# Hybrid decoder layer on eight cores: split first loads, other buffer placement, half-sized FFN weight transfers, fewer GpSimd passes, a planner that knows when GpSimd holds VectorE up

## The chip, the cores and the metric

One Trainium2 chip with 8 NeuronCores. Every core runs the same program on its own share of the batch: one prompt sequence of 2048 tokens (16 tiles of 128 tokens) and 16 sample sequences of 8 tokens (one tile of 128). Weights are read by each core from HBM. Nothing is exchanged between cores. The time is the device time of the slowest core, in microseconds.

## The reference, cut to what matters

```python
a = rmsnorm(h, norm_mix)
u, vg, q, k, vm, o, zi, zf = jnp.split(a @ w_in, SPLITS, axis=-1)   # 1024 -> 3080
u = gelu(u); vg = layernorm(gelu(vg), g, b)
y_gm = u * (tril(W_s) @ vg + b_s)               # per head, chunks of 128 positions
# mLSTM, chunks of 128, state C (128x128), n, m carried from chunk to chunk
D = b[..., :, None] - b[..., None, :] + ig[..., None, :]            # causal
m_t = max(g, max(D)); w_intra = exp(D - m_t)
s = (q k^T) * w_intra
num = s v + w_inter * (q C);  den = sum(s) + w_inter * (q n)
h_ml = num / max(|den|, exp(-m_t))
C = dec * C + sum_s w_end[s] k[s] v[s]^T        # w_end = exp(D_last - m_new)
h = h + concat(y_gm, sigmoid(o) * rmsnorm(h_ml)) @ w_out
h = h + square(relu(rmsnorm(h) @ w_up)) @ w_down                    # 1024 -> 4096 -> 1024
h = h + sigmoid(rmsnorm(h) @ w_g) * (p @ w_p);  y = rmsnorm(h)
```

## The kernel before

The 17 tiles go in nine groups of two (the sample tile is a group by itself) through the mixing layer, then all 17 through the FFN in four quarters of 1024 hidden columns, and then through the embedding stage C.

Per group `gi` the mixing layer has stages, whose names are the planner's tags: **N** (RMSNorm; the rows are squared and scaled on ScalarE, transposed on TensorE, multiplied by the gain on VectorE into `AT`), **U** and **V** (projections for the gMLP, GELU, LayerNorm, the mix with `WM` and the bias), **P** (the gates' projection and those with w_o, w_m, w_q, w_k), **G** (the gate rows: scans, differences and a bf16 split of the row maximum on 4 partitions of `ROWX`, `ROWL`, `R3`, all on VectorE, then two small fp32 transposes and matmuls) and **M** (the mLSTM chunk and the output projection with `WOUT`). **B** is the FFN, `BN` its norms, `SU` the update of the sample states.

The program is not written in the order in which it runs. Every operation is first recorded with a cost, its reads and its writes; `Plan.due` gives it a rank by its group, and `Plan.schedule` then plays the engines forward with these costs, taking for each engine the operation that could start first, by rank among those that could. The order that comes out is fixed for each engine, and each engine works through its own in that order, waiting on semaphores. Where the plan expects TensorE to be idle, `o.fill` puts in matmuls with no use (`pb<-IDB,ONEB`, 128x512), so that its clock stays up. All operations are emitted from one line, so the profile's rows have one line number (L252, L276 for DMAs) and are told apart by names and shapes: `AR` is the one SBUF arena, `pb` PSUM, `CPK` the constants, `SMALL` per-tile scalars.

DMAs issued by GpSimd (POOL) carry the input rows of the first groups and all weights, converting fp32 to bf16; SyncE's carry the rest. Each engine's DMAs start in its order. The FFN weights lie where the mixing weights were: `w_up0` over w_u and w_v, `w_down0` over w_m and w_o, `w_up1` over w_q and w_k, `w_down1` over w_out, so each can be fetched only when the last group has used what lies there. The first FFN tiles' inputs `A2T[0]` and `GT[0]` lie over `VN`, `XH`, `GROW`, `BROW` and `WM` of stage V.

In stage M each tile has on GpSimd: mask plus gate column (`big`), the values times w_end (`vw`), the state times its decay, and a cast of the state; in stage V the gain and the bias of the LayerNorm.

## Time and profile before

| | |
|---|---|
| median of 3 runs | 948.75 us (947.06 to 1102.32) |
| the profiled execution | 947.8 us |
| span of its slowest core (6) | 946.0 us |
| spans of the eight cores | 937.6 to 946.0 us |
| TensorE busy on core 6 | 898.7 us |
| VectorE, ScalarE, GpSimd busy | 569.1, 400.3, 256.3 us |
| mixing layer, then FFN, then stage C | about 0 to 355, to 770, to 946 us |

The span runs from the first to the last instruction of a core; 1.8 us lie around it in the profiled execution. Busy time of TensorE holds the matmuls without use as well.

### The profile page before, as it was taken

To read this page: it belongs to the slowest core of one execution; us is meant where nothing else is said; L and a number is where in the kernel's file an instruction comes from. 1 tells how busy PE (TensorE), PEld (TensorE's weight loads), DVE (VectorE), ACT (ScalarE), POOL (GpSimd) and SP (SyncE) were. 2 spreads that over 40 slices of the span, in tenths; PEclk is the share of its full clock that TensorE was granted. 3 is DMA by queue.
4 is the path that set the end of the run, shared out by engine and by line. 5 is a ranking of instruction groups with operands and counts; after the bars stand their busy time and mean duration, and the time that the engine had idled before them with its cause. 6 is when DMAs were issued, how large, how long until landed. Compare 5 with 4: busy or idle time off the path is not lost.

```text
span 946.0 us, 17404 instructions; the slowest of 8 cores (937.6 to 946.0 us)
## 1 busy us (share of the span) xinstructions
PE 898.7 (95%) x5953; PEld 539.9 (57%) x6022; DVE 569.1 (60%) x1064; ACT 400.3 (42%) x743; POOL 256.3 (27%) x353
## 2 busy tenths in 40 slices
PE   7888999999999979899999999999999999999995
PEld 3566676767667655455555555555555555545552
DVE  3777675865987587455444555555444456656665
ACT  2756557648564555343112221112211426436443
POOL 3455363534745453010000000110000103213222
PEclk9989999999999989999999999999999999999998
DMA  8992322043000699700047111591003402102112
GB/s 182 219 157 46 102 90 91 13 114 66 2 2 1 101 174 217 156 1 1 1 63 116 45 45 45 99 169 58 1 6 45 90 7 85 50 34 85 45 45 89
DMA packets 24807, 70.01 MB, mean 74 GB/s; under 512 B 2044, under 2 KB 4240, under 8 KB 22928
## 3 DMA queue, kind: packets, MB, share of 16 engines
q0 software_dynamic: 13456, 34.61, 22.5%
q1 hardware_dynamic: 11264, 34.29, 10.4%
q8 instruction: 49, 0.80, 0.3%
q14 instruction: 38, 0.31, 0.1%
HBM read 80.65 MB, written 18.12 MB: 104 GB/s over the span
## 4 chain that ended last, share of the span: by engine, by line
PE 81%; DVE 8%; DMA 4%; issue 3%; ACT 2%; POOL 1%; DVEq 0%; POOLq 0%; ACTq 0%
PE pb L252 81%; DVE AR L252 7%; DMA AR<-w_down 4%; ACT AR L252 2%; POOL SMALL L252 1%; DVE SMALL L252 1%; ACT L252 0%; DVEq L235 0%; DVE MPREV L252 0%; DVE CPK L252 0%; POOL AR L276 0%; POOLq L283 0%; POOLq L235 0%; ACTq L235 0%; POOL AR L252 0%
## 5 line engine op out<-in xcount | busy, mean ns | idle before, releaser
L252 PE MATMUL pb<-AR 128*128 128x512 bf16 (+5 forms) x5156 | 840.1, 321 | 23.7 <-DVE AR L252 14.2
L252 PEld LDWEIGHTS pb<-AR 128*128 128x128 bf16 (+1 forms) x5218 | 486.1, 99 | 351.0 <-issue 33.4
L252 ACT ACTIVATE AR<-pb 128x384 f32<-128x384 f32 (+7 forms) x376 | 177.7, 489 | 394.8 <-PE pb L252 309.7
L252 DVE TENSOR_TENSOR AR<-AR,pb 128x512 f32<-128x512 f32 (+3 forms) x226 | 132.7, 591 | 160.8 <-PE pb L252 159.6
L252 DVE TENSOR_TENSOR AR<-AR 128x384 bf16<-128x384 f32 (+7 forms) x254 | 144.4, 571 | 93.9 <-ACT AR L252 91.2
L252 ACT ACTIVATE AR<-AR 128x1024 bf16<-128x1024 f32 (+4 forms) x120 | 99.6, 835 | 67.7 <-DVE AR L252 36.0
L252 POOL TENSOR_SCALAR SMALL<-SMALL 128x1 f32<-128x1 f32 x85 | 28.4, 334 | 236.4 <-ACT AR L252 209.4
L252 POOL TENSOR_TENSOR AR<-AR 128x516 bf16<-128x516 bf16 (+3 forms) x68 | 80.8, 1199 | 34.1 <-ACT AR L252 26.0
L252 ACT ACTIVATE AR<-AR,SMALL 128x1024 bf16<-128x1024 f32 (+1 forms) x68 | 71.6, 1060 | 35.2 <-POOL SMALL L252 21.3
L252 POOL TENSOR_TENSOR SMALL<-SMALL,NEGH 128x1 f32<-128x1 f32 (+1 forms) x102 | 71.2, 702 | 34.3 <-DVE SMALL L252 16.7
L252 DVE TENSOR_TENSOR AR<-pb,CPK 128x1024 bf16<-128x1024 bf16 (+1 forms) x52 | 62.0, 1199 | 28.7 <-PE pb L252 28.5
L252 DVE TENSOR_TENSOR AR<-pb,AR 128x512 bf16<-128x512 f32 (+2 forms) x85 | 46.9, 579 | 22.6 <-PE pb L252 20.2
L252 POOL CAST AR<-AR 128x256 bf16<-128x256 f32 (+1 forms) x33 | 18.2, 552 | 127.8 <-PE pb L252 92.9
L252 PE MATMUL pb<-IDB,AR 128*128 128x128 bf16 x578 | 46.1, 219 | 3.9 <-DVE AR L252 2.5
L252 PEld LDWEIGHTS pb<-IDB,AR 128*128 128x128 bf16 x578 | 38.3, 98 | 15.5 <-issue 6.4
L252 POOL TENSOR_TENSOR AR<-KTOKS,CPK 128x1024 bf16<-128x1024 bf16 x8 | 15.3, 1914 | 116.2 <-PE pb L252 116.2
L252 DVE SCALAR_TENSOR_TENSOR AR<-AR,pb 128x512 f32<-128x512 f32 (+1 forms) x51 | 34.1, 682 | 17.8 <-PE pb L252 10.3
L252 PE MATMUL pb<-IDB,ONEB 128*128 128x512 bf16 x124 | 30.7, 401 | 6.6 <-DVE CPK L252 6.6
L252 ACT ACT_TABLE_LOAD x24 | 30.8, 1283 | 12.6 <-DMA AR<-xp 9.7
L252 DVE SCALAR_TENSOR_TENSOR AR<-AR,SMALL 128x1024 f32<-128x1024 f32 x17 | 22.1, 1301 | 11.8 <-POOL SMALL L252 11.6
L252 DVE SCALAR_TENSOR_TENSOR AR<-AR 128x1024 f32<-128x1024 f32 (+2 forms) x26 | 26.2, 1009 | 0.8
L252 ACT ACTIVATE AR<-pb,AR 128x129 f32<-128x129 f32 (+1 forms) x68 | 20.0, 368 | 12.7 <-PE pb L252 12.6
(67 smaller groups left out, 229.8 us busy)
## 6 DMA issues: line engine op xcount, KB each, us to landing
AR<-w_up POOLq DMA_DIRECT2D x4, 2048.0 KB, 19.7
AR<-w_down POOLq DMA_DIRECT2D x4, 2048.0 KB, 28.5
y_p<-AR SPq DMA_DIRECT2D x16, 512.0 KB, 2.6
AR<-xp POOLq DMA_DIRECT2D x4, 1024.0 KB, 18.3
hscr<-AR SPq DMA_DIRECT2D x8, 512.0 KB, 2.7
AR<-xp SPq DMA_DIRECT2D x4, 1024.0 KB, 8.0
AR<-hscr SPq DMA_DIRECT2D x8, 512.0 KB, 15.0
AR<-sC SPq DMA_DIRECT2D x8, 512.0 KB, 4.5
```

The costliest lines, as they stand in the source:

```text
L252: ins = getattr(e, name)(**kw)
```

## The change

- **First loads.** The constants come in two parts, the first two input tiles and w_u in two halves each (`w_u2`); `rpk` and `wsT` (the gMLP row constants and mixing matrices) and the third group's rows are now issued in the first block, ahead of w_v and w_m, rather than after the first norms. A first ScalarE instruction on `ONEB` comes at the start.
- **Buffers.** `CSB`, `QTD`, `AT[1]`, `AT[2]`, `UT[1]` and `QCSS` lie at the low end of the arena, where `A2T[0]`, `A2T[1]` and `GT[0]` come to lie.
- **FFN weights** come in halves (`load_q`), each half with its own wait.
- **GpSimd** loses three passes per tile: the mask is added to the PSUM rows by VectorE and the gate column becomes the bias of the exponential, which is now four ScalarE instructions of 128 columns and not one of 512; w_end multiplies the keys while VectorE copies them out of PSUM; the LayerNorm bias and the position bias become one matmul with 9 rows per head (`BL`, `BSR`), built once by `thirds`.
- **Planner.** `o.lock` marks GpSimd passes of more than 16 elements and the VectorE operations that have two full SBUF inputs or are a copy or tensor_scalar within SBUF; such a VectorE operation is planned no earlier than the end of the GpSimd pass. Fills are counted differently at the start (`WARM`, `COLD`), and transfer rates are changed. `P.move` adds offsets to ranks from the table `MOVES`, which is empty.

```diff
+        o.lock = eng == "pool" and not dma and _nelem(writes[0]) > 16
+        if eng == "dve" and not dma:
+            full = [a for a in reads if _nelem(a) == _nelem(writes[0]) and not isinstance(a, V)]
+            o.lock = len(full) > 1 or (len(full) == 1 and not isinstance(writes[0], V)
+                                       and calls[0][0] in ("tensor_copy", "tensor_scalar"))
...
+                    if o.lock and e == "dve":
+                        s = max(s, port - 0.13)
...
-                spare = s - free[e] - 0.9 - (4.0 if late is not None and late.dma else 0.0)
-                o.fill = int(spare / FILL) if spare > 2 * FILL else 0
+                cold = free[e] == 0.0
+                spare = s - max(free[e], WARM) - 0.9 - (4.0 if late is not None and late.dma else 0.0)
+                o.fill = int(spare / (COLD if cold else FILL)) if spare > 2 * FILL else 0
...
+                if o.lock and e == "pool":
+                    port = o.fin
+                    dirty.add("dve")
...
+        WU2 = [WIN["u"][:, 4 * i:4 * i + 4, :].rearrange("p a n -> p (a n)").rearrange("p (k n) -> p k n", k=8) for i in range(2)]
+
+        def win(nm, hp):
+            if nm == "u":
+                return WU2[hp], 0
+            return WIN[nm], hp * 256
...
+        NAT = 4
+        AT, UT = [None] * NAT, [None] * NAT
+        CSB = [A.bf(8 * 128, ("p (j e) -> p j e", dict(j=8))) for _ in range(2)]
+        QTD = [A.bf(8 * 128, ("p (j t) -> p j t", dict(j=8))) for _ in range(2)]
+        AT[1] = A.bf(8 * 256, k8(8))
+        AT[2] = A.bf(8 * 256, k8(8))
+        UT[1] = A.bf(4 * 256, h4)
+        QCSS = A.f32(4 * 129, h4)
+        UT[2] = A.bf(4 * 256, h4)
         VN = [A.f32(512) for _ in range(2)]
         XH = [A.bf(512) for _ in range(2)]
         GROW = A.f32(512)
         BROW = A.f32(512)
         WM = A.bf(2 * 512, ("p (y h t) -> p y h t", dict(y=2, h=4)))
         BSR = A.bf(2 * 512, ("p (y t) -> p y t", dict(y=2)))
-        NAT = 4
-        AT = [A.bf(8 * 256, k8(8)) for _ in range(NAT)]
+        BL = A.bf(512)
+        AT[3] = A.bf(8 * 256, k8(8))
+        AT[0] = A.bf(8 * 256, k8(8))
+        UT[3] = A.bf(4 * 256, h4)
+        UT[0] = A.bf(4 * 256, h4)
...
-        QCSS = A.f32(4 * 129, h4)
-        VW = [A.bf(4 * 130, h4)[:, :, 0:129] for _ in range(2)]
         KTOK = [A.bf(512, h4) for _ in range(2)]
-        CSB = [A.bf(8 * 128, ("p (j e) -> p j e", dict(j=8))) for _ in range(2)]
-        QTD = [A.bf(8 * 128, ("p (j t) -> p j t", dict(j=8))) for _ in range(2)]
...
-        A2T = [R.bf(8 * 384, g3)]
+        A2T = [R.bf(8 * 384, g3) for _ in range(2)]
         GT = [R.bf(8 * 384, g3)]
         RL = [R.f32(384) for _ in range(2)]
-        A2T += [R.bf(8 * 384, g3) for _ in range(2)]
+        A2T += [R.bf(8 * 384, g3)]
         GT.append(R.bf(8 * 384, g3))
...
         P.tag = "start"
-        dma(CPK[:], cpk, eng="pool")
-        load_x(GROUPS[0], eng="pool")
-        load_win("u")
         memset("dve", ONEB[:], 1.0)
-        memset("dve", BSR, 0.0)
-        memset("dve", ONEF, 1.0)
-        cp("dve", IDB[:], IDF)
-        memset("pool", NEGH[:], -0.5)
+        dma(CPK[:, 0:192], cpk[:, 0:192], eng="pool")
+        load_x(GROUPS[0], eng="pool", one=True)
+        for i in range(2):
+            dma(WU2[i].rearrange("p k n -> p (k n)"), w_u2[i], eng="pool")
+        dma(CPK[:, 192:512], cpk[:, 192:512], eng="pool")
+        row_load()
+        ws_load(0, BIG[0], "pool")
         load_x(GROUPS[1], eng="pool")
         load_win("v")
+        load_x(GROUPS[2], eng="pool")
...
+        cp("dve", IDB[:], IDF)
...
+        def thirds(p, out, mcol):
+            q = QTD[0].rearrange("p j t -> p (j t)")
+            c1, r1, c2 = q[0:9, 0:512], QCSS.rearrange("p h e -> p (h e)")[0:9, 0:512], q[0:9, 512:1024]
+            cp("dve", c1, p)
+            tt("dve", r1, p, c1, ALU.subtract)
+            cp("dve", c2, r1)
+            tt("dve", r1, r1, c2, ALU.subtract)
+            ts("dve", r1, r1, CPK[0:9, mcol + 2:mcol + 3], ALU.mult)
+            stt("dve", r1, c2, CPK[0:9, mcol + 1:mcol + 2], r1, ALU.mult, ALU.add)
+            stt("dve", out, c1, CPK[0:9, mcol:mcol + 1], r1, ALU.mult, ALU.add)
+
+        def bias_rows(ty, row):
+            p = ps("M")
+            mmx([(p[0:9, :], SELB[:, 0:9], WM[:, ty].rearrange("p h t -> p (h t)"), True, False),
+                 (p[0:9, :], SEL1[0:1, 0:9], row, False, True)])
+            thirds(p[0:9, :], BSR[0:9, ty, :], 61)
+
+        def bias_cols():
+            p = ps("M")
+            mmx([(p[0:9, :], SEL1[0:1, 16:25], rp[:, 512:1024], True, False)] +
+                [(p[0:9, h * 128:(h + 1) * 128], SEL1[0:1, 0:9], ONEF[0:1, :], False, h == 3) for h in range(4)])
+            thirds(p[0:9, :], BL[0:9, :], 58)
+        def mix_consts(ty, t0, m01):
             ts("dve", m01, MSK[:, ty, :], -1.0, ALU.is_ge)
             tt("dve", WM[:, ty], t0, m01.unsqueeze(1).to_broadcast([128, 4, 128]), ALU.mult)
...
-                tt("pool", vn, vn, GROW, ALU.mult)
                 xh = XH[t["n"] % 2]
-                tt("pool", xh, vn, BROW, ALU.add)
+                tt("pool", xh, vn, GROW, ALU.mult)
...
-                mmx([(pmf, ONEB[:], BSR[:, ty, :], True, False)] +
-                    [(pm[:, h, :], xh[:, h * 128:(h + 1) * 128], WM[:, ty, h, :], False, h == 3) for h in range(4)])
+                hs_ = [slice(h * 128, (h + 1) * 128) for h in range(4)]
+                mmx([(pm[:, h, :], xh[:, hs_[h]], WM[:, ty, h, :], True, False) if k_ == 0 else
+                     (pm[:, h, :], BL[0:9, hs_[h]], BSR[0:9, ty, hs_[h]], False, True)
+                     for h in range(4) for k_ in range(2)])
...
-                tt("pool", big, MSK[:, ty, :].unsqueeze(1).to_broadcast([128, 4, 128]),
-                   aat[:, j, :].unsqueeze(2).to_broadcast([128, 4, 128]), ALU.add)
                 pk = psb("M")
                 trs([(pk[:, h * 128:(h + 1) * 128], kt[:, h, tk], IDB[:]) for h in range(4)])
-                cp("dve", ktok, pk[:, 0:512].rearrange("p (h d) -> p h d", h=4))
-                vw = VW[n % 2] if ty == 0 else VWS[:, :, 0:129]
-                tt("pool", vw, va, wend.unsqueeze(2).to_broadcast([128, 4, 129]), ALU.mult)
+                tt("dve", ktok, pk[:, 0:512].rearrange("p (h d) -> p h d", h=4),
+                   wend.unsqueeze(2).to_broadcast([128, 4, 128]), ALU.mult)
                 pc = ps("M").rearrange("p (h t) -> p h t", h=4)
                 mmx([(pc[:, h, :], OH[:, h, :], r3[:, tk], True, True) for h in range(4)])
-                tt("dve", big, pc, big, ALU.add)
-                act(big, big, AF.Exp)
+                tt("dve", big, pc, MSK[:, ty, :].unsqueeze(1).to_broadcast([128, 4, 128]), ALU.add)
+                for h in range(4):
+                    act(big[:, h, :], big[:, h, :], AF.Exp, bias=aat[:, j, h:h + 1])
...
-                        mmx([(pair(pu, b)[:, i, :], ktok[:, 2 * b + i, :], vw[:, 2 * b + i, :], True, True)
+                        mmx([(pair(pu, b)[:, i, :], ktok[:, 2 * b + i, :], va[:, 2 * b + i, :], True, True)
...
-            dma(WU[qd % 2], w_up[qd], eng="pool", after=af)
-            dma(WD[qd % 2], w_down[qd], eng="pool")
+            for w_, s_ in ((WU, w_up), (WD, w_down)):
+                for hf in range(2):
+                    dma(w_[qd % 2][:, hf * 4:hf * 4 + 4, :], s_[qd][:, hf * 4:hf * 4 + 4, :], eng="pool", after=af)
...
-                row_consts(nops[0][:1])
-                mix_consts(0, BIG[0], BIG[1][:, 0, :], nops[0][:1], "pool")
-                load_x(GROUPS[2], nops[0][:1], "pool")
+                row_consts()
+                bias_cols()
+                mix_consts(0, BIG[0], BIG[1][:, 0, :])
+                bias_rows(0, rp[:, 1024:1536])
                 load_win("m", after=nops[0][1:])
                 load_x(GROUPS[3], nops[0][1:], "pool")
```

The table of rates per transfer size, the matrix of selectors in `cpk` (columns 58 to 63) and the renamed loads are left out above. At four places the order of the instructions changes.

TensorE, the opening of the program; `IDB,ONEB` are the matmuls without use, `IDB,AR 128x128` the transposes of a group's rows, `AR 128x256` the projections with w_u, `AR 64x256` the gates. Before:

```order
1 L252 MATMUL pb<-IDB,ONEB 128x512 x58
2 L252 MATMUL pb<-IDB,AR 128x128 x16
3 L252 MATMUL pb<-IDB,ONEB 128x512 x5
4 L252 MATMUL pb<-AR 64x256 x8
5 L252 MATMUL pb<-AR 128x256 x32
6 L252 MATMUL pb<-IDB,ONEB 128x512 x3
```

After:

```order
1 L252 MATMUL pb<-IDB,ONEB 128x512 x20
2 L252 MATMUL pb<-IDB,AR 128x128 x16
3 L252 MATMUL pb<-IDB,ONEB 128x512 x6
4 L252 MATMUL pb<-AR 128x256 x8
5 L252 MATMUL pb<-AR 9x512
6 L252 MATMUL pb<-AR 9x128 x4
7 L252 MATMUL pb<-AR 64x256 x8
8 L252 MATMUL pb<-AR 128x512 x2
9 L252 MATMUL pb<-AR 128x256 x16
10 L252 MATMUL pb<-AR 9x512 x2
11 L252 MATMUL pb<-AR 128x256 x8
```

The matmuls without use ahead of the first transposes are 20, not 58, and 6, not 5, behind them. The 9-row matmuls of the bias and the gates now stand between the projections with w_u.

TensorE, the rows that follow; eight `AR 128x512` are one tile with w_v or w_m, `CPK,AR` the small transposes of the gate rows. Before:

```order
7 L252 MATMUL pb<-IDB,AR 128x128 x16
8 L252 MATMUL pb<-AR 128x512 x18
9 L252 MATMUL pb<-AR 64x256 x8
10 L252 MATMUL pb<-AR 128x256 x32
11 L252 MATMUL pb<-AR 128x512 x8
12 L252 MATMUL pb<-CPK,AR 128x128 x2
13 L252 MATMUL pb<-AR 128x512 x8
```

After:

```order
12 L252 MATMUL pb<-IDB,AR 128x128 x16
13 L252 MATMUL pb<-AR 128x512 x8
14 L252 MATMUL pb<-IDB,ONEB 128x512 x16
15 L252 MATMUL pb<-IDB,AR 128x128 x16
16 L252 MATMUL pb<-CPK,AR 128x128 x2
17 L252 MATMUL pb<-AR 128x512 x16
18 L252 MATMUL pb<-AR 128x8
```

Before, the second group's transposes are followed by both tiles with w_v (and two matmuls of the row constants), then by its gates and its projections with w_u, and only then by the first tile with w_m. Now one tile with w_v is followed by 16 matmuls without use, the third group's transposes and the gate rows, and then by the second tile with w_v and the first with w_m (128x512 x16).

GpSimd, the opening: the DMAs that it issues, each under the name of its source, behind those of `cpk`, `xp` (the first group) and `w_u`. Before:

```order
8 L252 MEMSET NEGH 128x8
9 L276 DMA AR<-xp 128x2048
10 L276 DMA AR<-w_v 128x4096
11 L252 MEMSET AR 128x1024 x2
12 L252 TENSOR_SCALAR SMALL<-SMALL 128x1
13 L252 TENSOR_TENSOR SMALL<-SMALL,NEGH 128x1
14 L252 TENSOR_SCALAR SMALL<-SMALL 128x1
15 L252 TENSOR_TENSOR SMALL<-SMALL,NEGH 128x1
16 L276 DMA AR<-wsT 128x512
17 L276 DMA AR<-rpk 1x16x128
18 L276 DMA AR<-w_m 128x4096
19 L276 DMA AR<-xp 128x2048 x2
```

After:

```order
8 L276 DMA CPK<-cpk 128x320
9 L276 DMA AR<-rpk 1x16x128
10 L276 DMA AR<-wsT 128x512
11 L276 DMA AR<-xp 128x2048
12 L276 DMA AR<-w_v 128x4096
13 L276 DMA AR<-xp 128x2048
14 L252 TENSOR_SCALAR SMALL<-SMALL 128x1
15 L252 TENSOR_TENSOR SMALL<-SMALL,NEGH 128x1
16 L252 TENSOR_SCALAR SMALL<-SMALL 128x1
17 L252 TENSOR_TENSOR SMALL<-SMALL,NEGH 128x1
18 L276 DMA AR<-w_m 128x4096
19 L276 DMA AR<-xp 128x2048
```

`rpk` and `wsT` stand ahead of w_v, not behind the first norms, and the third group's rows ahead of w_m.

GpSimd, end of the mixing layer: the FFN weight DMAs among the passes of the last prompt group and the sample group (`w_up` in row 168 is `w_up1`; `w_up0` was issued shortly before). Before:

```order
167 L252 TENSOR_TENSOR AR<-AR 128x512 x5
168 L276 DMA AR<-w_up 128x8x1024
169 L252 TENSOR_TENSOR AR<-CPK,AR 128x512 x2
170 L252 TENSOR_TENSOR AR<-AR 128x4x129
171 L252 TENSOR_TENSOR AR<-AR 128x516
172 L252 TENSOR_TENSOR AR<-AR 128x4x129
173 L252 CAST AR<-AR 128x4x129
174 L252 TENSOR_TENSOR AR<-AR 128x516
175 L276 DMA AR<-w_down 128x8x1024
```

After:

```order
140 L252 TENSOR_TENSOR AR<-AR 128x512 x4
141 L276 DMA AR<-w_up 128x4x1024
142 L252 TENSOR_TENSOR AR<-AR 128x516
143 L276 DMA AR<-w_up 128x4x1024
144 L276 DMA AR<-w_down 128x4x1024
145 L252 CAST AR<-AR 128x4x129
146 L252 TENSOR_TENSOR AR<-AR 128x516
147 L276 DMA AR<-w_down 128x4x1024
```

The five 128x512 passes are four, the two with the mask (`CPK,AR`) and the two of 128x4x129 by w_end are gone, and each weight is two DMAs of 4 of its 8 slices. The first half of `w_down0` stands directly behind the second of `w_up1`.

## Rows read from the trace of the kernel before

**Rows 1.** Page, part 1, core 6: busy us, share, instructions.

```profile
PE 898.7 (95%) x5953; PEld 539.9 (57%) x6022; DVE 569.1 (60%) x1064; ACT 400.3 (42%) x743; POOL 256.3 (27%) x353
```

**Rows 2.** Windows of 25 us, busy us by engine, granted clock, DMA share, GB/s.

```profile
50.00:75.00 25.00, 23.13 (x194) 17.78 (x195) 16.75 (x33) 16.46 (x32) 13.34 (x20) 0.89 0.80 129
325.00:350.00 25.00, 20.65 (x172) 15.98 (x172) 19.70 (x39) 13.03 (x30) 9.48 (x12) 0.86 0.91 167
475.00:500.00 25.00, 24.95 (x156) 15.07 (x155) 10.63 (x19) 5.54 (x13) 1.84 (x2) 1.00 0.56 81
```

**Rows 3.** Timeline, first 43 us: start, us, engine, instruction [idle before <-releaser].

```profile
6.60 15.00 PE L252 MATMUL pb<-IDB,ONEB 128*128 128x512 bf16 x58 [6.60 <-DVE CPK L252]
...
9.74 1.28 ACT L252 ACT_TABLE_LOAD   x1 [9.74 <-DMA AR<-xp]
...
13.37 2.19 ACT L252 ACTIVATE AR<-AR,SMALL 128x1024 bf16<-128x1024 f32 x2
...
24.66 4.63 PE L252 MATMUL pb<-AR 128*64 128x256 bf16 x40 [1.08 <-DVE AR L252]
...
31.44 11.93 PE L252 MATMUL pb<-AR 128*128 128x512 bf16 x66
```

**Rows 4.** DMA issues, then GpSimd timeline: KB each, us from issue to landing.

```profile
AR<-w_v POOLq DMA_DIRECT2D x1, 1024.0 KB, 22.3
AR<-w_m POOLq DMA_DIRECT2D x1, 1024.0 KB, 17.4
...
3.96 0.56 POOL L276 DMA_DIRECT2D AR<-w_v  x1
...
16.20 0.57 POOL L276 DMA_DIRECT2D AR<-w_m  x1
```

**Rows 5.** Waits of TensorE from 25 to 320 us: total us, times, longest.

```profile
PE pb L252 <- DVE AR L252: 10.7, 13, 2.0
PE pb L252 <- ACT AR L252: 1.5, 3, 0.9
```

**Rows 6.** Timeline 330 to 351 us; the last line from the TensorE timeline.

```profile
330.86 5.67 DVE L252 TENSOR_TENSOR AR<-AR 4x256 bf16<-4x256 f32 x1
...
333.21 3.05 POOL L252 TENSOR_TENSOR AR<-AR 128x516 bf16<-128x516 bf16 x3
...
336.68 0.59 PE L252 MATMUL pb<-AR 128*128 128x128 bf16 x4 [4.29 <-DVE AR L252]
...
346.45 4.69 PE L252 MATMUL pb<-IDB,ONEB 128*128 128x512 bf16 x21
```

**Rows 7.** DMA issues of FFN weights, their GpSimd issues, TensorE behind them.

```profile
AR<-w_up POOLq DMA_DIRECT2D x1, 2048.0 KB, 19.2
AR<-w_down POOLq DMA_DIRECT2D x1, 2048.0 KB, 36.6
...
312.83 0.98 POOL L276 DMA_DIRECT2D AR<-w_up  x1 [2.45 <-PE pb L252]
...
330.21 0.97 POOL L276 DMA_DIRECT2D AR<-w_up  x1 [7.71 <-PE pb L252]
...
345.00 0.94 POOL L276 DMA_DIRECT2D AR<-w_down  x1 [0.43 <-PE pb L252]
...
382.02 18.11 PE L252 MATMUL pb<-AR 128*128 128x512 bf16 x95 [3.46 <-DMA AR<-w_down]
```

**Rows 8.** Groups by form: count | busy us, mean ns | idle before.

```profile
L252 DVE TENSOR_TENSOR AR<-pb,CPK 128x1024 bf16<-128x1024 bf16 x51 | 61.8, 1218 | 28.1 <-PE pb L252 27.8
...
L252 ACT ACTIVATE AR<-AR 128x512 f32<-128x512 f32 x34 | 21.1, 630 | 16.7 <-DVE AR L252 14.9 <-DVE SMALL L252 1.7
...
L252 ACT ACTIVATE AR<-pb,AR 128x129 f32<-128x129 f32 x64 | 18.5, 369 | 11.8 <-PE pb L252 11.8
L252 POOL TENSOR_TENSOR AR<-CPK,AR 128x512 f32<-128x512 f32 x17 | 18.2, 1090 | 18.7 <-DVE AR L252 18.7
...
L252 DVE COPY AR<-pb 128x512 bf16<-128x512 bf16 x16 | 6.7, 423 | 10.4 <-PE pb L252 10.0 <-issue 0.3
```

86 lines of the change are left out of this document (56 added, 30 removed).

## The prediction, made before the changed kernel ran

> **What bounds the kernel.** I read the page's first part, then windows, then TensorE's timeline where its clock or busy time is low. TensorE is busy 95% of the span and no other engine reaches 61% [rows 1]. In the FFN it is busy 24.95 of 25 us at full granted clock [rows 2], so nothing that the change does there can show: what can be won is time that TensorE loses elsewhere. I find four such places. It begins its first projection only at 24.66 us, after 58 matmuls without use that run from 6.60 to 21.60 [rows 3]. From 25 to 320 us it waits 10.7 us in 13 waits for VectorE and 1.5 us for ScalarE [rows 5], and the granted clock there is below full, 0.89 in one window [rows 2]. At the end of the mixing layer it waits 4.29 us for VectorE, runs 21 matmuls without use in 4.69 us [rows 6], and has a clock of 0.86 [rows 2]. Last, its first matmul with w_down waits 3.46 us for the transfer, until 382.02 us [rows 7]. From there to the end it does the same work before and after. So the question is when the first w_down matmul starts.
>
> **The opening: 10 us earlier at first, nothing kept.** ScalarE has scaled the first two tiles at 13.37 + 2.19 = 15.56 us [rows 3], while the 58 matmuls end at 21.60; those above 20 are pure delay. The table load (1.28 us at 9.74, [rows 3]) moves ahead of the data, and the first tile can start when half the input is there. So the transposes run near 13.2 us and the first w_u matmul near 15 us, not 25, if the first half of w_u has landed by then (it is second in the queue): 10 us.
>
> But what follows waits for transfers. w_v is issued at 3.96 us and lands 22.3 us later, at 26.3 us [rows 4]. Before, TensorE wants it at 31.44 us [rows 3], so nobody waits; after, it is wanted near 21 and lands at about 27 (`rpk` and `wsT` stand ahead of it). The 9-row matmuls that build the bias, three of 512 fp32 columns, are in no row; I bound them by 0.2 us (the bf16 ones without use, 4.69/21) and by 1 us each, and they lie in this wait, so they count 0; without the wait they would cost up to 3 us. Then comes the order. After the first tile with w_v stand 16 matmuls without use and the transposes of the third group, whose input is now behind w_v. w_m was issued at 16.20 and landed at 33.6 [rows 4]; its place in the queue is now taken by that 1 MB of input. From w_v's 26.3 to w_m's 33.6, 1 MB and its small company take some 3.5 to 7 us, so the input lands near 30.5, and w_m near 36.8. ScalarE passes over each tile's rows twice, 2.19 us for a pass over two [rows 3], so 4.4 us, so these transposes run near 35 to 36 us, the second tile with w_v at 36.4 and the first w_m matmul near 38.2. Before, w_m's are the last eight of the 66 matmuls from 31.44 to 43.37 [rows 3], from about 41.5 us. That is 3.3 us earlier, but 40 matmuls that had been done by then (second group's gates and w_u, 4.6 us by the row at 24.66, [rows 3]) are still to do, and 1.4 us of the third group's transposes are done in advance. −3.3 + 4.6 − 1.4 = 0. I take **0 us**, ends −3 and +3: the head start is swallowed because TensorE stands in a fixed order behind a transfer and a norm that the planner times otherwise.
>
> **GpSimd's passes and their neighbours: −9 us.** Gone per tile are the mask pass (1.09 us, 17 of them, [rows 8]), one of w_end and one of the LayerNorm's bias, about 51 passes. None is on TensorE's path by itself. What they do is hold VectorE: a 4x256 operation on VectorE lasts 5.67 us, and ends just after a row of GpSimd passes that ends at 333.21 + 3.05 = 336.26 [rows 6]. I count half of the 12.2 us of waits [rows 5] as such stalls or queueing behind them, −6.1. The 18 matmuls without use that stand between 40 and 320 us cost 18 × 0.22 = 4 us and are gone; they fill gaps, so half is won, −2. The clock: 23.13 busy us at 0.89 lose 2.5 us [rows 2]; half comes back, −1.3. Added on VectorE: the copy of the keys (0.42 us, [rows 8]) becomes a multiplication, at half of 1.22 us [rows 8] plus little, 0.7 us: 16 × 0.25 = 4 us on an engine with room. Added on ScalarE: four exponentials of 128 columns with a bias column; the nearest row is 128x129 with a pointer, 369 ns [rows 8], so 4 × 0.37 = 1.48 against 0.63, +0.85 us per tile; floor 0, because the four can overlap. The mask is added where an addition already stood, 0. Of these 17 × 0.85 = 14 us little is on the path, since a second tile's projections lie beside it; I charge +0.5. The sum is −6.1 − 2 − 1.3 + 0.5 = **−9 us**. Ends: −4 if the waits only move to the next engine, −14 if all waits for VectorE go.
>
> **The transition and the FFN weights: −13.5 us in all at the first w_down matmul.** The row of stalls goes: VectorE's 5.67-us operation gets no run of five passes before it, and the buffers under the first FFN tiles die early, so that the norms' transposes need not wait. Counting the 4.29 us wait, some 2 us of half clock and some 2 of the useless matmuls, TensorE could be at its first w_down matmul at 382.0 − 3.5 − 9 − 8 = 361.5 us. But the weights decide. Before, `w_up0` is issued at 312.83, when the last matmul with w_v frees its place, `w_up1` at 330.21, and `w_down0` at 345.00 and landed 36.6 us later, 381.6 [rows 7]. From the first issue to the last landing are 68.8 us of transfers in which the queue shares its bandwidth with the sample states and spilled rows (DMA 91% busy, [rows 2]). Halves move the first issue forward: half of `w_up0` lies over w_u alone, which the last group frees about 5.5 us earlier. `w_down0`'s first half stands directly behind `w_up1`. The same bytes are moved. So the chain ends at 312.8 − 9 − 5.5 + 68.8 = 367.1 us if the queue never runs dry, and up to 3 us later if it does (`w_up1` still waits for the last group's keys, some 22 us after the first issue, and one w_up takes 19.2, [rows 7]). I take the middle, 368.6: 13.4 us earlier than 382.0. The wait for w_down thus grows from 3.5 to about 7 us. Behind it 0.9 us of sample work stands that had stood before it.
>
> From w_v's landing to w_m's, 7.3 us, lie 1024 KB of w_m and at least as much input [rows 4], and 2048 KB of w_up take 19.2 us [rows 7]: the smaller transfers show no price of their own, and I set none. The Trainium skill, page "DMA: Bandwidth & Descriptors", section "Anatomy of one DMA — SWDGE (gpsimd) path", gives each transfer about 2.0 us beside the time of its bytes, which speaks against the halves. As an estimate from that page, three more transfers ahead of the first w_down matmul would bring it some 6 us later, to about 375.
>
> **The sum.** 946.0 − 13.4 + 0.9 = 933.5 us span, + 1.8 around it (947.8 against 946.0) = 935.3. The profiled run lies 0.95 us under the median of 948.75, so 936.3 for a median; I say **936 us**. Its own range: the opening's ±3, the middle's −5 to +5 and the bubble's ±1.5 give 929 to 942.
>
> **Rivals.**
> (1) *The head start stays.* If the third group's norm and w_m arrive earlier than I count, 6 to 10 us of the opening reach the end, the weights' chain starts that much sooner too. 936 − 9 = 927. For it: the useless matmuls above 20 are sheer delay; against it: 26.3 us for w_v in any case.
> (2) *The weights' chain is no shorter.* If half transfers cost more, or GpSimd's queue issues the later halves late, or the chain before had been paced by sharing that now meets the earlier start, the first w_down matmul comes only some 6 us earlier: 943. For it: DMA 91% busy in this stretch [rows 2]. The page's figure above would end near here too.
> (3) *The transfers do not bind.* Half a w_down is enough to begin with, and TensorE goes on when it is ready, at 361.5: 936 − 7 = 929. For it: the sample states could be moved in time; against it: w_down waited already before.
> (4) *Slower.* The four exponentials stand in series with everything that a tile needs after them. ScalarE is at 16.46 of 25 us in the mixing layer [rows 2]; if the exponentials, the earlier scalings and the PSUM copies take it over some 20 us, TensorE waits for it in each tile: 17 × 0.85 = 14.5 us more on the path, plus the queueing behind a busy engine, up to as much again. With the −9 turned to +14.5 and more, and the chain of weights behind it, 958. It decides where ScalarE exceeds 20 of 25 us between 75 and 325 us.
> That the change does not do what it says: the planner's order with half the useless matmuls gone might only replace them by waits at half clock; that is the upper end of my own range, 942.
>
> **Chances.** Own forecast 0.40, (2) 0.20, (3) 0.18, (1) 0.15, (4) 0.07. For 8 in 10 the range takes in (1), (2) and (3) to their larger part: 922 to 947; below 922 the opening and the transfers both would have to give all, above 947 lies (4). No change that a measurement can tell is within 2%, 929.8 to 967.7 us. Below 929.8 lie (1), over half of (3) and the low edge of the first, 0.28; above 967.7 a small part of (4), 0.03; the rest 0.69.
>
> **What would show it.** The first 128x256 matmul near 15 us, the first with w_m near 38, and between them a wait of 5 us or more of TensorE for a transfer or for ScalarE: else (1). VectorE without an operation of 5 us near 320, and waits of TensorE for VectorE from 25 to 310 us near 6, not 12: else the middle term. The first w_down matmul near 368 behind a wait of about 7 us for the transfer: no wait means (3), near 376 means (2). GpSimd busy some 55 us less, ScalarE some 14 us more, over 20 in a window of 25 us (4). If the FFN is no longer seamless, all of this is wrong.

## The result and the profile after

| | median | against the kernel before |
|---|---|---|
| forecast | 936 us (922 to 947) | 0.9866 |
| changed kernel | 941.36 us | 0.9946 (0.9932 to 0.9961) |
| kernel before, same runs | 946.82 us | 1 |

The changed kernel is 5.1 us faster by the ratio, where 12.75 were forecast; the time itself lies in the range. In some executions of every kernel the cores of one die are slowed, which the ratios leave out and the medians do not, so that nobuild and nofill below, half of whose executions are slowed, have medians of 935.38 and 941.34 us where the others alone give 923.4 and 925.4. Spans of the cores are 933.7 to 941.1 us (937.6 to 946.0 before); the slowest is core 7.

The page of the changed kernel, part 1, to be read against [rows 1]:

```profile
PE 910.4 (97%) x6035; PEld 542.7 (58%) x6035; DVE 545.7 (58%) x1083; ACT 407.1 (43%) x793; POOL 204.8 (22%) x314
```

TensorE is busy 11.7 us longer than before, in a span that is 4.9 us shorter. GpSimd is busy 51.5 us less, ScalarE 6.8 us more. TensorE at 97% waits for next to nothing; what is left to explain is its own work. The waits of TensorE from 25 to 320 us, which were 12.2 us for VectorE and ScalarE [rows 5], and then those from 320 to 400 us, each as total, times, longest:

```profile
PE pb L252 <- DVE AR L252: 0.9, 1, 0.9
PE pb L252 <- DVE SMALL L252: 0.2, 1, 0.2
```
```profile
PE pb L252 <- DMA AR<-w_down: 5.5, 1, 5.5
PE pb L252 <- ACT AR L252: 2.9, 2, 1.9
```

So the waits that the change was to take away are gone, more of them than I had counted, and yet the first FFN transfer at the end of the mixing layer goes out only some 8 us earlier, where 14.5 were forecast. Here are groups of TensorE's instructions by form over the whole span: shape, count, busy us, mean ns. First of the kernel before:

```profile
L252 PE MATMUL pb<-AR 128*128 128x128 bf16 x396 | 31.7, 224 | 5.9 <-DVE AR L252 5.2 <-issue 0.2
...
L252 PE MATMUL pb<-AR,ONEB 128*128 128x512 bf16 x10 | 4.1, 406 | 0.0
```

and of the changed kernel:

```profile
L252 PE MATMUL pb<-AR 128*128 128x128 bf16 x396 | 39.7, 221 | 0.0
...
L252 PE MATMUL pb<-IDB,ONEB 128*128 128x512 bf16 x70 | 17.4, 401 | 5.2 <-DVE CPK L252 5.2
L252 PE MATMUL pb<-AR 9*128 9x128 bf16 x68 | 15.3, 225 | 0.0
...
L252 PE MATMUL pb<-AR 1*9 1x512 f32 x6 | 4.4, 826 | 1.2 <-DMA AR<-rpk 1.2
L252 PE MATMUL pb<-AR 1*128 1x512 f32 x4 | 3.8, 1096 | 0.0
...
L252 PE MATMUL pb<-AR 1*9 1x128 f32 x8 | 1.9, 416 | 0.0
```

The same 396 matmuls of 128 columns take 39.7 us and not 31.7, and 68 new ones with 9 rows (four for each of 17 tiles) take 15.3 us. They replaced one matmul of 512 columns per tile. Matmuls without use are 70, 17.4 us, where there had been 124. In the records of one mix, a 128-row matmul of 128 columns is followed after 0.056 us by another of its kind, but after 0.16 us by a 9-row one, and a 9-row one is followed after 0.157 us (all from start to start). The mix alternates: eight such steps, 1.27 us a tile, where before four and one of 512 columns took 0.44 us. That is 0.83 x 17 = 14 us more work on the engine that bounds the kernel. The 1-row and 9-column matmuls that build the bias (the last three rows, of which the four of 1 x 128 stood in the kernel before as well) are busy 10.1 us together, in part at half clock.

The opening, TensorE's timeline of core 7:

```profile
15.55 1.03 PE L252 MATMUL pb<-AR 128*128 128x256 bf16 x8 [0.29 <-DVE AR L252]
17.75 16.43 PE L252 MATMUL pb<-AR 1*9 1x512 f32 x49 [1.17 <-DMA AR<-rpk]
33.97 1.65 PE L252 MATMUL pb<-IDB,AR 128*128 128x128 bf16 x16
35.46 1.89 PE L252 MATMUL pb<-AR 128*128 128x512 bf16 x8
37.19 3.62 PE L252 MATMUL pb<-IDB,ONEB 128*128 128x512 bf16 x16
...
42.61 0.41 PE L252 MATMUL pb<-CPK,AR 128*128 128x128 f32 x2 [0.91 <-DVE AR L252]
```

The first w_u matmul is at 15.55 us and not at about 25 [rows 3]. But then 49 matmuls of several shapes take 16.43 us without a wait. The windows say why: the column before the last two is the granted clock, on core 7 half of the full one (1.2 GHz and not 2.4) for 15 us,

```profile
20.00:25.00 5.00, 5.00 (x16) 2.71 (x15) 3.40 (x6) 1.60 (x4) 0.29 (x2) 0.50 1.02 185
25.00:30.00 5.00, 5.00 (x19) 2.23 (x17) 1.02 (x2) 3.79 (x6) 1.63 (x4) 0.50 1.02 270
30.00:35.00 5.00, 5.00 (x22) 2.34 (x22) 2.16 (x4) 1.40 (x3) 2.40 (x4) 0.50 1.00 190
35.00:40.00 5.00, 5.00 (x31) 2.52 (x29) 5.00 (x8) 4.34 (x6) 2.03 (x4) 0.98 0.97 259
```

and on core 2, with the same program, only for a part of 15 to 20 us:

```profile
15.00:20.00 5.00, 5.00 (x22) 2.16 (x19) 2.71 (x7) 0.00 (x0) 1.13 (x2) 0.66 1.06 290
20.00:25.00 5.00, 5.00 (x32) 3.09 (x31) 3.51 (x6) 3.06 (x6) 0.96 (x2) 1.00 1.03 184
25.00:30.00 5.00, 5.00 (x40) 2.78 (x38) 3.55 (x7) 3.54 (x6) 3.56 (x6) 1.00 1.02 264
```

Core 7 loses 0.19 x 5 + 0.5 x 15 + 0.02 x 5 = 8.6 us to the clock there (its clock is 0.81 from 15 to 20 us), core 2 0.34 x 5 = 1.7 us. Their spans differ by 7.4 us. The other six lose 3.4 to 6.8 us, and their spans lie between: the core that loses least is the first to end, and the one that loses most is the last.

What TensorE did before the clock fell is not the same on all cores. On seven it fell 0.4 to 3.9 us after the first 1-row matmul, ahead of which it had waited 0.4 to 1.2 us. On core 2 it was at half from 15.0 to 18.4 us, before any 1-row matmul (the first is at 18.95), and behind two waits:

```profile
13.32 0.61 PE L252 MATMUL pb<-IDB,AR 128*128 128x128 bf16 x8 [2.17 <-ACT AR L252]
14.57 0.62 PE L252 MATMUL pb<-IDB,AR 128*128 128x128 bf16 x8 [0.64 <-ACT AR L252]
```

Core 2 reaches w_v at 28.69 us, 0.36 us after it has landed: at the full clock the opening is nearly as fast as the transfer of w_v lets it be.

The end of the mixing layer, GpSimd's issues and the first w_down matmul, against [rows 7]:

```profile
305.26 0.84 POOL L276 DMA_DIRECT2D AR<-w_up  x1 [3.36 <-PE pb L252]
...
327.81 0.83 POOL L276 DMA_DIRECT2D AR<-w_up  x1 [5.64 <-PE pb L252]
...
338.34 0.74 POOL L276 DMA_DIRECT2D AR<-w_down  x1 [3.93 <-PE pb L252]
...
343.21 0.80 POOL L276 DMA_DIRECT2D AR<-w_down  x1 [2.31 <-PE pb L252]
```
```profile
375.56 20.48 PE L252 MATMUL pb<-AR 128*128 128x512 bf16 x96 [5.49 <-DMA AR<-w_down]
```

The first transfer goes out at 305.26 us, 7.6 us earlier than before, and the first w_down matmul starts 70.3 us later at 375.56, 6.5 us earlier than before. From there to the end it is 565.5 us (564.0 before). The first w_down matmul waits for the second half of w_down0, which lands at 375.4; the first half had landed at 362.6. On the eight cores it waits 2.3 to 5.5 us; on three of them the profile puts the wait down to VectorE, and the matmul starts there 0.5 to 1.3 us after the landing. The operation on VectorE that held TensorE up at 330.86 [rows 6] takes 0.42 us and not 5.67:

```profile
328.99 0.42 DVE L252 TENSOR_TENSOR AR<-AR 4x256 bf16<-4x256 f32 x1
```

### The profile page after: what moved, and what is told of

Read it like the earlier page. It is cut to its first block, busy times and chain, and to the rows that moved or that the text cites. A ratio compares the mean times of both kernels' runs of the same rounds, so it can differ in the third digit from the quotient of the medians.

```text
span 941.1 us, 17487 instructions; the slowest of 8 cores (933.7 to 941.1 us)
## 1 busy us (share of the span) xinstructions
PE 910.4 (97%) x6035; PEld 542.7 (58%) x6035; DVE 545.7 (58%) x1083; ACT 407.1 (43%) x793; POOL 204.8 (22%) x314
## 4 chain that ended last, share of the span: by engine, by line
PE 90%; DMA 5%; issue 1%; ACT 1%; POOL 1%; DVE 1%; POOLq 0%; ACTq 0%; DVEq 0%
PE pb L252 90%; DMA AR<-w_down 3%; DMA AR<-rpk 1%; ACT AR L252 1%; DVE AR L252 1%; POOL SMALL L252 1%; POOL AR L276 0%; POOL CPK L276 0%; POOLq L283 0%; POOL AR L252 0%; DVE SMALL L252 0%; ACTq L235 0%; POOLq L235 0%; DVEq L235 0%; ACTq L283 0%
## 5 line engine op out<-in xcount | busy, mean ns | idle before, releaser
L252 PE MATMUL pb<-AR 128*128 128x512 bf16 (+5 forms) x5298 | 867.6, 321 | 8.2 <-DMA AR<-w_down 5.5
L252 PEld LDWEIGHTS pb<-AR 128*128 128x128 bf16 (+1 forms) x5298 | 495.2, 99 | 352.8 <-issue 25.5
L252 DVE TENSOR_TENSOR AR<-AR 128x384 bf16<-128x384 f32 (+7 forms) x253 | 127.7, 508 | 94.8 <-ACT AR L252 91.7
L252 ACT ACTIVATE AR<-AR 128x1024 bf16<-128x1024 f32 (+5 forms) x171 | 109.9, 678 | 74.1 <-DVE AR L252 41.5
L252 POOL TENSOR_SCALAR SMALL<-SMALL 128x1 f32<-128x1 f32 x85 | 30.6, 360 | 259.7 <-ACT AR L252 208.0
L252 DVE TENSOR_TENSOR AR<-pb,CPK 128x1024 bf16<-128x1024 bf16 (+2 forms) x69 | 73.0, 1071 | 20.6 <-PE pb L252 20.2
L252 DVE TENSOR_TENSOR AR<-pb,AR 128x258 f32<-128x258 f32 (+3 forms) x87 | 49.2, 583 | 50.1 <-PE pb L252 46.6
L252 POOL TENSOR_TENSOR SMALL<-SMALL,NEGH 128x1 f32<-128x1 f32 (+1 forms) x102 | 68.7, 679 | 42.7 <-DVE SMALL L252 31.6
L252 POOL TENSOR_TENSOR AR<-AR 128x512 bf16<-128x512 f32 (+2 forms) x37 | 43.1, 1173 | 38.5 <-ACT AR L252 36.7
L252 DVE SCALAR_TENSOR_TENSOR AR<-AR,pb 128x512 f32<-128x512 f32 (+1 forms) x51 | 34.2, 682 | 23.2 <-PE pb L252 15.3
L252 ACT ACT_TABLE_LOAD x22 | 28.2, 1283 | 6.8 <-PE pb L252 4.9
L252 ACT ACTIVATE AR<-pb,AR 128x129 f32<-128x129 f32 (+1 forms) x68 | 20.1, 364 | 15.3 <-PE pb L252 15.3
L252 PE MATMUL pb<-IDB,ONEB 128*128 128x512 bf16 x70 | 17.4, 401 | 5.2 <-DVE CPK L252 5.2
## 6 DMA issues: line engine op xcount, KB each, us to landing
AR<-hscr SPq DMA_DIRECT2D x8, 512.0 KB, 15.8
```

The costliest lines, as they stand in the source:

```text
L252: ins = getattr(e, name)(**kw)
```

## The experiments

All times are medians, with the ratio to the kernel before and its 95% interval. "First transfer" is the mean over the cores of the time at which GpSimd issues the first part of `w_up0`, a mark for the length of the mixing layer; it is 311.0 us in the kernel before and 303.0 in the changed one. The mark compares only kernels in which the planner puts the same work ahead of it: in nobuild and nolock it stands at 302.4 and 304.4, though they are faster than the changed kernel.

| kernel | median us | ratio (interval) | first transfer us |
|---|---|---|---|
| changed | 941.36 | 0.9946 (0.9932 to 0.9961) | 303.0 |
| grouped | 933.83 | 0.9874 (0.9852 to 0.9895) | 293.2 |
| rows128 | 930.62 | 0.9833 (0.9813 to 0.9853) | 289.8 |
| open58 | 946.35 | 1.0002 (0.9992 to 1.0011) | 308.4 |
| gapfill | 940.44 | 0.9934 (0.9918 to 0.9950) | 301.8 |
| downfirst | 924.09 | 0.9725 (0.9666 to 0.9784) | 290.5 |
| fullw | 941.85 | 0.9893 (0.9847 to 0.9939) | 296.7 |
| poolmask | 944.56 | 0.9950 (0.9915 to 0.9984) | 302.4 |
| nobuild | 935.38 | 0.9733 (0.9645 to 0.9820) | 302.4 |
| latebuild | 931.93 | 0.9835 (0.9810 to 0.9860) | 296.8 |
| nofill | 941.34 | 0.9781 (0.9740 to 0.9821) | 292.3 |
| nolock | 932.98 | 0.9845 (0.9822 to 0.9868) | 304.4 |
| best | 921.67 | 0.9739 (0.9722 to 0.9755) | 289.8 |

Beside downfirst, fullw, poolmask and nobuild the executions of the kernel before that the ratios use scattered more (945.9 to 959.9 us) than beside the others (944.2 to 950.7), which makes the ratios of these four lower by some 0.003 (an estimate, from the mean of 949.8 and the median of 947.0 us of those runs). Where they are compared with rows128, the spans of the slowest core in the profiled executions are given too.

**grouped: the 9-row matmuls behind the 128-row ones.**

```diff
-                mmx([(pm[:, h, :], xh[:, hs_[h]], WM[:, ty, h, :], True, False) if k_ == 0 else
-                     (pm[:, h, :], BL[0:9, hs_[h]], BSR[0:9, ty, hs_[h]], False, True)
-                     for h in range(4) for k_ in range(2)])
+                mmx([(pm[:, h, :], xh[:, hs_[h]], WM[:, ty, h, :], h == 0, False) for h in range(4)] +
+                    [(pm[:, h, :], BL[0:9, hs_[h]], BSR[0:9, ty, hs_[h]], False, h == 3) for h in range(4)])
```

> The changed kernel with one edit: in the gMLP mix the four 128-row matmuls of a tile stand first and the four 9-row matmuls of the bias behind them, instead of alternating. Same arithmetic, same number of matmuls. Theory A (the bias matmuls are TensorE work that ate the gain): in the trace of the changed kernel a 128-row matmul of 128 columns followed by a 9-row one starts it 0.16 us later, and a 9-row one is followed after 0.157 us, where two 128-row ones are 0.056 us apart, so alternating costs 8 x 0.16 = 1.27 us a tile and grouping leaves two changes of row count, about 0.65 us: 17 x 0.6 = 10 us less work on TensorE, of which 6 to 10 us come out of the time (about 932 to 935 against 941). Rival B (TensorE's waits for VectorE come back as soon as it is faster, or the FFN weight transfers set the time): less than 2 us, and the sum of TensorE's waits between 25 and 320 us grows from 1 to 3 us back to 8 us or more, or the wait for w_down grows by as much as is saved.

The first transfer is 9.8 us earlier, as theory A said (10 us less work), and the time 7.5 us shorter. TensorE's waits between 25 and 320 us stay at 0.8 to 2.8 us on all cores: rival B falls in its first form. In its second it holds in part: the wait for w_down is 4.2 to 7.6 us, against 2.3 to 5.5 in the changed kernel, and longer on six of the eight.

**rows128: the same matmuls over all 128 rows.**

```diff
+        memset("dve", BL, 0.0)
+        memset("dve", BSR, 0.0)
...
-                     (pm[:, h, :], BL[0:9, hs_[h]], BSR[0:9, ty, hs_[h]], False, True)
+                     (pm[:, h, :], BL[:, hs_[h]], BSR[:, ty, hs_[h]], False, True)
```

> The changed kernel with the bias matmuls over all 128 rows (BL and BSR are set to zero at the start and only 9 rows hold values), in the same alternating order, so that no row count changes between matmuls. Theory A (the change of row count costs 0.1 us each time): a tile's mix takes 8 x 0.056 = 0.45 us instead of 1.27, 14 us less TensorE work in all, about 3 to 4 us faster than the grouped order, 928 to 932. If it is the load of weights that costs (eight loads a tile for 128 columns each), it takes as long as alternating 9-row ones, and the time stays at 941. Rival B (waits return): less than 2 us.

13.2 us earlier at the first transfer, 10.7 us in the time. The number of weight loads is the same and the order alternates as before, so loads as such are not the price: it is the step between a 128-row and a 9-row matmul. TensorE's forms between 75 and 300 us, changed kernel first, then this one:

```profile
L252 PE MATMUL pb<-AR 128*128 128x128 bf16 x347 | 33.3, 220 | 0.0
...
L252 PE MATMUL pb<-AR 9*128 9x128 bf16 x52 | 11.7, 225 | 0.0
```
```profile
L252 PE MATMUL pb<-AR 128*128 128x128 bf16 x400 | 28.4, 219 | 0.0
```

399 matmuls in 45.0 us busy there, 400 in 28.4 here. The two rows of the changed kernel overlap in time, so the difference is more than was won: by the starts it is 13 tiles x 0.83 = 10.8 us in this stretch.

**open58: the opening's 58 matmuls without use put back** (the changed kernel with that one count at 58 and not 20).

```diff
+                o.fill = {48: 58}.get(o.idx, o.fill)
```

> The changed kernel with 58 matmuls without use ahead of the first transposes, as the kernel before had, and not 20. Theory C (the head start is lost to TensorE's half clock from about 19 to 35 us, which follows the gaps in its work between 11 and 18 us): the first projection starts near 22 to 24 us, 7 us later, the granted clock is 1.0 in 20 to 35 us on all cores, the cores' spans move together (spread under 4 us instead of 7.4) and the slowest core ends within 2 us of the changed kernel. Theory D (the forecast's: transfers swallow the head start): also within 2 us, but then because TensorE waits for w_v, the third group's input or w_m less than it does in the changed kernel, and the half clock stays. Theory E (the head start reaches the end): 5 to 8 us slower.

5 us slower, first transfer 5.4 us later: theory E. The head start reaches the end, which my forecast denied. The half clock does not go away either: on six cores it comes later (core 1), and two keep the full clock up to 40 us:

```profile
20.00:25.00 5.00, 4.02 (x27) 1.98 (x25) 3.37 (x7) 0.00 (x0) 0.00 (x0) 1.00 1.02 184
25.00:30.00 5.00, 5.00 (x16) 2.47 (x13) 3.87 (x7) 2.11 (x4) 0.85 (x2) 0.52 0.97 264
30.00:35.00 5.00, 5.00 (x20) 2.42 (x19) 0.56 (x1) 3.84 (x6) 1.63 (x5) 0.50 1.00 192
```

That speaks against theory C as it was put: here TensorE had been working without a gap until 21.5 us, and the gaps between 11 and 18 us are gone. A gap of 0.98 us remains at 21.5 us, 3.7 us before this core's clock falls, and the first 1-row matmul stands 1.7 us before it.

**gapfill: matmuls without use in the gaps of the opening.**

```diff
+                o.fill = {48: 26, 54: 3, 80: 8, 60: 6}.get(o.idx, o.fill)
```

> The changed kernel with matmuls without use in the gaps of the opening: 26 ahead of the first tile's transposes (20 before), 3 ahead of the second's, 8 ahead of the first w_u matmul (6 before) and 6 ahead of the bias matmul that waits for rpk. Theory C (the half clock from 19 to 35 us follows the gaps): the granted clock is 1.0 in 20 to 35 us on all cores, and the slowest core ends 4 to 7 us earlier, near 935. Theory D (transfers set the pace up to 40 us, so the half clock costs nothing): same time, within 1.5 us. If the half clock comes although the gaps are filled, the filler is not what the clock wants, and the time stays.

0.9 us, which the intervals do not tell from nothing. On four cores the clock is full from 15 to 35 us, with all the 1-row matmuls in that stretch (two of them fall to about 0.83 between 35 and 45), on the other four it is half for 3 to 10 us. So the gaps have a part in it and are not all.

**nobuild: without the matmuls that build the biases**, on rows128.

```diff
-                bias_cols()
...
-                bias_rows(0, rp[:, 1024:1536])
```

> The kernel with the 128-row bias matmuls (930.6 us), which leaves out the prompt tiles' bias of the gMLP mix: BL and BSR stay zero for them, the 1-row and 9-row matmuls that build them at the start and the VectorE operations behind them are gone. Theory F (TensorE's half clock between 19 and 35 us comes with those matmuls, which use 1 to 9 rows or 9 columns of the array): the granted clock stays 1.0 on all cores from 15 to 40 us, the spread of the cores falls under 4 us, and the slowest core is 5 to 8 us faster, 923 to 926. Theory C (the half clock follows the gaps in the work): it stays half for 5 to 15 us, and only the 3 us of the work left out are saved: 927 to 929.

Its ratio is 0.010 under that of rows128 and its slowest span 8.4 us shorter (921.4 against 929.8); its spans are 917.4 to 921.4 us, a spread of 4.0 us. The gaps of the opening are still there, and yet three cores keep the full clock from 15 to 35 us, and the others lose 1.7 to 3.4 us in it (core 0):

```profile
20.00:25.00 5.00, 5.00 (x34) 3.13 (x33) 0.01 (x1) 4.07 (x7) 1.24 (x4) 1.00 1.03 177
25.00:30.00 5.00, 3.14 (x26) 1.67 (x25) 3.47 (x5) 4.26 (x6) 2.82 (x5) 1.00 0.96 261
```

Theory F holds in part: without these matmuls the clock is low for 0 to 7 us a core, where it is 7 to 14 in rows128, but it is not full on all. Four 1-row matmuls are left in this kernel (those of the row constants, near 20 us), so it does not show what a kernel with none would do. The planner made another order with fewer operations, so that the 8 us are not all the clock's. It also shows where the opening ends up once TensorE is quick: it now waits for w_v, which lands at 28.5 us (core 0),

```profile
28.61 4.49 PE L252 MATMUL pb<-AR 128*128 128x512 bf16 x24 [1.36 <-DMA AR<-w_v]
```

**latebuild: the same matmuls and those of the row constants, held back until the first tile's w_v projection**, on downfirst (below).

```diff
-            return P.add("pe", calls, reads, [items[0][0]], cost)
+            return P.add("pe", calls, reads, [items[0][0]], cost, after=tuple(hold))
...
+                if gi == 0 and j == 0:
+                    hold[:] = [P.ops[-1]]
+                    row_consts()
+                    bias_cols()
+                    mix_consts(0, BIG[0], BIG[1][:, 0, :])
+                    bias_rows(0, rp[:, 1024:1536])
+                    hold[:] = []
...
-                row_consts()
-                bias_cols()
-                mix_consts(0, BIG[0], BIG[1][:, 0, :])
-                bias_rows(0, rp[:, 1024:1536])
```

> The kernel with 128-row bias matmuls and w_down0 ahead of w_up1 (924.1 us), with the 1-row and 9-row matmuls that build the biases held back until TensorE has done the first tile's w_v projection, so that they stand near 40 us and not near 18 us. Theory F (the half clock comes with these matmuls): the granted clock is 1.0 from 15 to 30 us and half in some stretch after them, between 38 and 55 us. Theory C (it follows the gaps in TensorE's work between 11 and 18 us, which stay): the half clock stays where it was, 20 to 30 us. The time by F: 920 to 926, depending on what stands in the half-clock stretch; by C: 923 to 926.

From 15 to 25 us the clock is full on all eight cores, although the gaps before it are still there; seven of the cores have low stretches between 25 and 45 us. On these seven one begins 2.5 to 5 us after the first of the matmuls (31.0 to 33.7 us), as F said. Two of them have another, from 28.2 to 31.8 us, ahead of these matmuls and behind three waits of 0.8 us, and the eighth keeps the full clock through them: F is not the whole cause here either. It is slower than downfirst all the same (ratio 0.9835 against 0.9725; slowest span 930.1 against 922.8 us): the new order has 98 matmuls without use ahead of the FFN's w_down where downfirst has 58, 40 x 0.22 = 9 us, and more waits (4 to 6 us between 25 and 320 us).

**downfirst: w_down0 ahead of w_up1**, on rows128.

```diff
-        load_q(1)
+        load_q(1, [o for o in P.ops if o.tag == "P8" and o.eng == "pe"])
```

> The kernel with the 128-row bias matmuls (930.6 us), and the four transfers of w_up1 and w_down1 made to wait until TensorE has done all of the last group's projections, so that both halves of w_down0 go into the queue ahead of them. Theory G (the chain of FFN weight transfers sets when TensorE can start on w_down: it waited 5.1 to 8.8 us for it in the kernel with 128-row bias matmuls): those waits vanish, since 2 MB of weights less stand ahead of w_down0, and 4 to 8 us come out of the time: 923 to 927. Rival H (the transfers are bound by the bandwidth shared with the spilled rows and sample states, or TensorE then waits for ScalarE's norms instead): under 2 us.

GpSimd's issues there, and the wait for w_down in rows128, core 4:

```profile
293.39 0.84 POOL L276 DMA_DIRECT2D AR<-w_up  x1 [3.35 <-PE pb L252]
...
324.80 0.83 POOL L276 DMA_DIRECT2D AR<-w_down  x1 [5.74 <-PE pb L252]
...
329.67 0.80 POOL L276 DMA_DIRECT2D AR<-w_down  x1 [2.21 <-PE pb L252]
330.47 1.49 POOL L276 DMA_DIRECT2D AR<-w_up  x2
```
```profile
363.63 11.56 PE L252 MATMUL pb<-AR 128*128 128x512 bf16 x41 [8.84 <-DMA AR<-w_down]
```

No core waits for w_down any more (5.1 to 8.8 us in rows128), and the median is 6.5 us shorter, the slowest span 7.0 (by the ratios, whose interval is wide, 10): theory G. w_up1 is wanted only by the second quarter of the FFN.

**fullw: FFN weights whole again**, on rows128.

```diff
+            dma(WU[qd % 2], w_up[qd], eng="pool", after=af)
+            dma(WD[qd % 2], w_down[qd], eng="pool")
-            for w_, s_ in ((WU, w_up), (WD, w_down)):
-                for hf in range(2):
-                    dma(w_[qd % 2][:, hf * 4:hf * 4 + 4, :], s_[qd][:, hf * 4:hf * 4 + 4, :], eng="pool", after=af)
```

> The kernel with the 128-row bias matmuls (930.6 us), with the FFN weights fetched whole again, as in the kernel before. Forecast's theory (the halves bring the first transfer 5.5 us forward, and the whole chain with it): 4 to 7 us slower, 935 to 938, with the wait for w_down up from 5 to 9 us to 10 to 15. Rival I (each half pays a fixed cost of some 2 us, so that halves give back what they bring): within 1.5 us of 930.6 or faster.

First transfer 6.9 us later (5.5 forecast), and TensorE's wait for w_down 15.8 to 18.4 us:

```profile
372.36 21.21 PE L252 MATMUL pb<-AR 128*128 128x512 bf16 x96 [18.39 <-DMA AR<-w_down]
```

By the ratios it is 0.006, about 6 us, slower; by the slowest spans 9 us, by the medians 11. Halves pay here, and not only by the earlier start: from the first transfer to the first w_down matmul are 70.4 us on the mean of the cores in rows128 and 73.1 here. The Trainium skill, page "DMA: Bandwidth & Descriptors", section "Anatomy of one DMA — SWDGE (gpsimd) path", gives each transfer some 2 us of fixed cost; the rival with that cost (I) falls.

**poolmask: mask and gate column on GpSimd again, one exponential**, on rows128.

```diff
+                tt("pool", big, MSK[:, ty, :].unsqueeze(1).to_broadcast([128, 4, 128]),
+                   aat[:, j, :].unsqueeze(2).to_broadcast([128, 4, 128]), ALU.add)
...
-                tt("dve", big, pc, MSK[:, ty, :].unsqueeze(1).to_broadcast([128, 4, 128]), ALU.add)
-                for h in range(4):
-                    act(big[:, h, :], big[:, h, :], AF.Exp, bias=aat[:, j, h:h + 1])
+                tt("dve", big, pc, big, ALU.add)
+                act(big, big, AF.Exp)
```

> The kernel with the 128-row bias matmuls (930.6 us), with the mask and the gate column added by GpSimd again and one exponential of 512 columns instead of four of 128 with a bias. Forecast's theory (GpSimd's passes hold VectorE, TensorE waits for it): TensorE's waits between 25 and 320 us go from 3 us back to 6 or more, 2 to 6 us slower. Rival K (the planner's knowledge of the exclusion removes the stalls whether or not GpSimd has that pass, and the four exponentials cost as much as the pass): within 1.5 us.

The time rises by 11 us by the ratios (12 by the slowest spans), nearly twice the upper end of what I gave. TensorE's waits are 4.5 to 6.6 us on the cores, 2 to 4 more than in rows128:

```profile
PE pb L252 <- DVE AR L252: 3.1, 5, 0.9
PE pb L252 <- ACT AR L252: 0.6, 2, 0.4
```

The first transfer is 12.6 us later, of which the waits explain a third and 17 more matmuls without use (3.7 us) another. What the rest is stays open: the planner makes another order of it, in which the work ahead of that mark is not the same, and I did not separate these.

**nolock: the planner without its knowledge of the exclusion**, on downfirst.

```diff
-                    if o.lock and e == "dve":
-                        s = max(s, port - 0.13)
```

> The kernel with 128-row bias matmuls and w_down0 ahead of w_up1 (924.1 us), with a planner that does not delay VectorE's marked operations to the end of a GpSimd pass (the order of the kernel comes out otherwise). If the planner's knowledge is what took away TensorE's waits for VectorE: these rise from about 2 us between 25 and 320 us back to 8 or more, 5 to 10 us slower. If the fewer GpSimd passes alone did it: waits under 4 us, and a time within 2 us but for the 45 matmuls without use that it plans (up to 6 us).

11 us slower by the ratios, 9 by the slowest spans. The waits of TensorE are 4.3 to 6.2 us between 25 and 320 us, against 1.4 to 3.0 in downfirst, and 25 more matmuls without use are planned ahead of the FFN, 25 x 0.22 = 5.4 us. Neither branch of the expectation came about, 8 us or more of waits or under 4. By these numbers the fewer passes (and all else that changed) take away most of the 12.2 us of waits of the kernel before, and the planner's knowledge some 3 us of them (an estimate from these rows); what the planner takes for a gap and fills costs as much as the waits themselves.

**nofill: without the two runs of 16 matmuls without use**, on downfirst.

```diff
+                o.fill = {162: 0, 1606: 0}.get(o.idx, o.fill)
```

> The kernel with 128-row bias matmuls and w_down0 ahead of w_up1 (924.1 us), without the two runs of 16 matmuls without use (near 35 us and near 291 us, 3.62 us each). Theory L (the planner expected waits there that do not exist, so they are pure delay): 4 to 7 us faster, 917 to 920. Rival M (the norms that follow are not ready earlier, or the clock falls to half): TensorE waits as long there, or the granted clock falls under 0.9 in the 25 us behind, and the time is within 1.5 us.

No gain (slowest span 923.9 against 922.8 us). TensorE's timeline with them (downfirst, core 0) and without (core 5):

```profile
293.91 3.62 PE L252 MATMUL pb<-IDB,ONEB 128*128 128x512 bf16 x16
297.61 0.55 PE L252 MATMUL pb<-IDB,AR 128*128 128x128 bf16 x7
```
```profile
297.95 0.61 PE L252 MATMUL pb<-IDB,AR 128*128 128x128 bf16 x8 [3.55 <-ACT AR L252]
```

What had been 3.62 us of useless work is a wait of 3.55 us for ScalarE. Rival M; these matmuls stand in a true gap, and only look like delay. Where the first run of 16 stood, near 38 us, TensorE now waits too, and behind these waits seven cores fall to half clock for 3 to 7 us, which none does there in downfirst (core 5):

```profile
40.00:45.00 5.00, 3.55 (x10) 1.59 (x11) 4.72 (x13) 3.08 (x5) 0.00 (x0) 0.50 1.04 177
```

**best: downfirst with the filled gaps of gapfill.**

```diff
+                o.fill = {50: 26, 56: 3, 82: 8, 62: 6}.get(o.idx, o.fill)
```

> The kernel with 128-row bias matmuls and w_down0 ahead of w_up1 (924.1 us), with matmuls without use in the gaps of the opening (26 ahead of the first tile's transposes, 3 ahead of the second's, 8 ahead of the first w_u matmul, 6 ahead of the bias matmul that waits for rpk). In the changed kernel the same filling shortened the half clock between 19 and 35 us on most cores and removed it on four, for about 1 us of the slowest core. If the parts add up: 921 to 924. If the filling moves the transposes back by as much as the clock gives: 924 to 926.

The best kernel of the series, 24.6 us under the kernel before and 19.7 under the changed one. Its interval overlaps downfirst's, so the filled gaps are not shown to add anything.

## Why the prediction came out wrong

The direction was right, and so was that the waits would shrink; the gain was off by a term that I had not priced, and by one that I had priced at nothing with the wrong reason. That the time still lies in the range is owed to the width of the range and to errors of opposite sign, not to the sum.

- **The step that failed: "one of the LayerNorm's bias", counted as a pass gone from GpSimd and nothing added.** I costed what that edit adds on VectorE and ScalarE and never on TensorE, the engine that I had named as the bound. The 9-row matmuls cost 14 us by the records; removing the change of row count gave 13.2 us at the end of the mixing layer and 10.7 us in the time. The diff showed three more matmuls a tile (eight for five), and the prediction says nothing of them; by columns they are the same (4 x 128 for 512). The price is in the step between shapes, and the trace of before had no such step, so that it needed a range with a high end. (The forecast's own range, 929 to 942, is narrower than its three ends add up to, 926.5 to 945.5.)
- **The opening, forecast 0 (-3 to +3), gave at least 5 us.** The first w_u matmul came at 15.55 us (forecast near 15). That transfers and the third group's norm swallow the head start is refuted by open58, which gives back 5.4 us, and by the sign that I had named: a wait of 5 us or more between the first w_u and the first w_m matmul was to show it, and there is none. TensorE did not wait for w_v on any core; on core 7 it was late for it, since it ran at half clock. What is right in it is the landing of w_v, forecast at 27 us: it comes at 28 to 28.6, and it would hold up a quicker opening (nobuild). The 1-row and 9-column matmuls that I had counted as 0 in the wait for w_v filled that time, and on seven cores the clock fell behind them; nobuild, without most of them, is 8 us faster than rows128. So the head start is partly lost, as I said, but to causes that I had not named, the clock's part being 1.7 to 8.6 us by core. Rival (1), 6 to 10 us kept, was the nearer one.
- **The middle, forecast -9 (-4 to -14), is a remainder that no run separates.** From the kernel before to rows128 the first transfer moves 21.2 us. Take off 6.9 for the earlier release (fullw) and 5.4 for the opening (open58), and 8.9 remain for GpSimd's passes, their neighbours and the planner, if the parts add up. That this is near 9 does not show the terms to be right. The waits fell to 1.1 us, not to about 6. The matmuls without use between 40 and 320 us, which I had counted as gone (-2), are 18 as before, 16 of them in one place:

```profile
305.78 3.62 PE L252 MATMUL pb<-IDB,ONEB 128*128 128x512 bf16 x16
```

And poolmask, which gives one of the three passes back to GpSimd, costs 11 us by itself. The four exponentials did not come near the path:

```profile
L252 ACT ACTIVATE AR<-AR 128x128 f32<-128x128 f32 x68 | 20.9, 390 | 12.6 <-DVE AR L252 12.6
```

68 of them at 390 ns (369 by the nearest row), and yet ScalarE's busy time, which counts overlapping records once, rose by 6.8 us and not by 14. The slower rival (4) was to be decided by ScalarE over 20 of 25 us between 75 and 325 us, where the highest of core 7 is 19.32; in 50 to 75 us it was at 20.47, and even there TensorE was busy all 25.00 (its price, 936 + 9 + 14.5, is 959.5 and not 958):

```profile
50.00:75.00 25.00, 25.00 (x217) 19.43 (x216) 12.20 (x29) 20.47 (x40) 10.68 (x15) 1.00 0.91 163
```

- **The chain of weights was right, its start was not.** 68.8 us from first issue to landing, up to 3 more, was the forecast; 70.3 us the measurement. Only the first issue came late, at 305.26 us and not at 298.3. The halves brought the first issue forward by 5.5 us forecast, 6.9 measured in fullw. The wait for w_down was 5.5 us for about 7 on this core. The first w_down matmul near 376 was to be the sign of rival (2), and it came at 375.56; but what (2) says, that the chain is no shorter because halves cost more, fullw refutes. That the chain binds is shown by downfirst. I had put rival (3) at 0.18 with the argument that half a w_down is enough; it is not, since each of its matmul groups runs over all 8 slices, and the first group starts when the second half has landed, 12.8 us after the first half.
- **The sum.** Forecast at the first transfer: 0 - 9 - 5.5 = -14.5 us. Measured: -8.0, made of -6.9 (fullw), -5.4 (open58), the remainder of -8.9, and +13.2 (rows128) for the step that was left out. At the first w_down matmul -6.5 against -13.4, and -4.9 against -12.5 in the span.

What stays open is the cause of the half clock, and why two cores with the same program keep it for 3 and for 17 us. The runs show that it is shorter both when these matmuls are left out or moved and when the gaps ahead of them are filled, and that it also comes behind waits alone (core 2, nofill).

## What to carry to other kernels

Where TensorE bounds a kernel, price each edit first on TensorE, also one that is meant for another engine: count the instructions that it adds there and look whether they have the shape of their neighbours. A matmul with few rows among full ones is cheap by its columns and dear by its place; putting those of one shape together turned a gain of 0.5% into one of 1.3%, padding with zeros to all 128 rows into one of 1.7%. When an early start seems to vanish, undo it in a kernel of its own before blaming a transfer. And order weight transfers by when they are wanted, not by their numbers.

## What the runs showed of the hardware

- A step between a 128-row and a 9-row matmul of 128 columns takes 0.16 us, between two 128-row ones 0.056 us, with the same number of weight loads. The Trainium skill, page "TensorE: Matmul & The Clock Gate", section "Why this matters for your kernels", says that a matmul over 32 rows takes the same time as one over 128; for a single one the traces agree (225 ns for 9 rows, 221 for 128), but in alternation it does not hold.
- TensorE's granted clock fell to half behind matmuls of 1 row in fp32 (on seven of eight cores of the changed kernel) and stayed there although TensorE was busy without a gap: for up to 17 us in the changed kernel, later when they stood later (open58, latebuild), and for 0 to 7 us when most were left out (nobuild). It fell behind waits alone as well: core 2 of the changed kernel at 15.0 us, behind waits of 2.17 and 0.64 us, and seven cores in nofill near 40 us. No run here tells the shares of the two. Cores with the same program differ by up to 7 us in it.
- Half a w_up or w_down, 1024 KB, showed no cost of its own against a whole one of 2048 KB: from the first issue to the first w_down matmul 70.4 us with halves (rows128), 73.1 with whole weights (fullw).
